# Attention's query staging moved one group earlier, with the third group staged in the opening part

**Trace summary.** How to read it: one execution, slowest core, us unless ns; L and a number is a source line. 1 busy time by engine, 2 the same in 40 slices (tenths; PEclk the granted TensorE clock), 3 DMA queues, 4 the chain that set the end, 5 groups by cost and what they waited for, 6 DMA issues and landing times. The chain is left out here.

```text
span 2654.8 us, 47277 instructions
## 1 busy us (share of the span) xinstructions
PE 2563.1 (97%) x18253; PEld 2485.1 (94%) x18253; DVE 1898.9 (72%) x2985; ACT 960.6 (36%) x1629; POOL 432.7 (16%) x288
## 2 busy tenths in 40 slices
PE   7999999999988999999999999999998899999998
PEld 6999999999957999999999999999977799999998
DVE  5797777635576778877758877496768858686685
ACT  4212112524243552221235223144537744243343
POOL 0000000400001420000015061001246637400002
PEclk9999999999998999999999999999999999999999
DMA  8455544422112244545443422234210032223232
GB/s 266 147 160 153 158 134 135 128 80 64 42 33 71 98 141 143 159 158 151 134 137 117 159 79 64 73 87 153 96 60 1 1 112 76 67 80 96 64 112 103
DMA packets 353398, 284.99 MB, mean 107 GB/s; under 512 B 30908, under 2 KB 313656, under 8 KB 353240
## 3 DMA queue, kind: packets, MB, share of 16 engines
q1 hardware_dynamic: 350616, 282.51, 34.6%
q10 hardware_dynamic: 2624, 0.33, 0.1%
HBM read 275.85 MB, written 4.98 MB: 106 GB/s over the span
## 5 line engine op out<-in xcount | busy, mean ns | idle before, releaser
L625 PE MATMUL ps<-h_hi,w_hi 128*128 128x320 f32 x2752 | 857.7, 312 | 6.2 <-DVE h_lo L809 4.2
L625 PE MATMUL ps<-h_hi,w_lo 128*128 128x320 f32 x2752 | 851.6, 309 | 0.0
L625 PE MATMUL ps<-h_lo,w_hi 128*128 128x320 f32 x2752 | 851.4, 309 | 0.0
L625 PEld LDWEIGHTS ps<-h_hi,w_hi 128*128 128x128 f32 x2752 | 517.7, 188 | 14.3 <-issue 9.5
L625 PEld LDWEIGHTS ps<-h_lo,w_hi 128*128 128x128 f32 x2752 | 517.8, 188 | 1.0 <-issue 0.5
L625 PEld LDWEIGHTS ps<-h_hi,w_lo 128*128 128x128 f32 x2752 | 517.5, 188 | 0.0
L591 ACT CAST w_hi<-w_raw 128x1024 fp32r<-128x1024 f32 x320 | 319.1, 1046 | 531.9 <-PE ps L625 511.3
L625 PE MATMUL ps<-hid_hi,w_hi 128*128 128x320 f32 x1408 | 437.2, 311 | 3.3 <-DVE hid_lo L1122 2.7
L600 DVE TENSOR_TENSOR w_lo<-w_raw,w_hi 128x1024 fp32r<-128x1024 f32 x320 | 429.5, 1383 | 13.2 <-ACT w_hi L591 8.8
L625 PE MATMUL ps<-hid_hi,w_lo 128*128 128x320 f32 x1408 | 435.1, 309 | 0.0
L625 PE MATMUL ps<-hid_lo,w_hi 128*128 128x320 f32 x1408 | 435.1, 309 | 0.0
(11 more groups left out here) (354 smaller groups left out, 3738.8 us busy)
## 6 DMA issues: line engine op xcount, KB each, us to landing
w_raw<-in_ffn_w_in_dram SPq DMA_DIRECT2D x176, 512.0 KB, 5.1
mod_raw<-in_mod_w_dram SPq DMA_DIRECT2D x64, 1024.0 KB, 5.1
w_raw<-in_ffn_w_out_dram SPq DMA_DIRECT2D x96, 512.0 KB, 4.3
w_raw<-in_even_w_in_dram SPq DMA_DIRECT2D x28, 512.0 KB, 4.3
w_raw<-in_ffn_w_out_dram SPq DMA_DIRECT2D x32, 384.0 KB, 5.7
mod_first<-in_mod_w_dram SPq DMA_DIRECT2D x4, 2048.0 KB, 14.5
w_raw<-in_even_w_out_dram SPq DMA_DIRECT2D x16, 512.0 KB, 4.3
w_raw<-in_odd_w_out_dram SPq DMA_DIRECT2D x16, 512.0 KB, 3.9
```

Source lines behind the costliest of these rows:

```text
L625: mm = nc.tensor.matmul(ps[:, 4 * s + 2 * n + b, 0:HALF], w[s][:, k, cols], tile_of(v, k)[:, b * HALF:(b + 1) * HALF], start=(first and k ...
```

**Starting point.**

| what | value |
|---|---|
| median of 3 runs | 2657.11 us (2656.37 to 2666.13) |
| profiled execution, its own time | 2656.58 us |
| span of the profiled execution | 2654.8 us |
| TensorE matmul busy | 2563.1 us, 97% |
| VectorE busy | 1898.9 us, 72% |
| ScalarE busy | 960.6 us, 36% |
| GpSimd busy | 432.7 us, 16% |
| attention, from the first query staging to the last staged query's first score product | 1974.8 to 2126.7 us of the span |

**Computes.**

```python
def one_block(qi):
    s = jnp.einsum('bqhgd,bkhd->bhgqk', qi, k, preferred_element_type=jnp.float32) * scale
    p = jax.nn.softmax(s, axis=-1).astype(v.dtype)
    return jnp.einsum('bhgqk,bkhd->bqhgd', p, v)
```

**Change tried.** Before, `stage(1)` came ahead of ScalarE's loop and in step 0 of VectorE's, and group g >= 2 was staged in step 4g - 7 on ScalarE and 4g - 6 on VectorE. Now group 2 is staged together with the opening: on ScalarE right behind `stage(1)`, on VectorE in step 1. Every group g >= 3 is staged in step 4g - 11 on ScalarE and 4g - 10 on VectorE, four steps sooner. The number of stagings, their size, the buffers and the waits inside `stage` are the same.

```diff
             for u in range(2):
                 exps(u)
             stage(1)
+            stage(2)
             for i in range(UNITS + 4):
                 if 0 <= i - 2 < UNITS:
                     evict(i - 2)
-                if i % 4 == 1 and i // 4 + 2 < len(GROUP_ORDER):
-                    stage(i // 4 + 2)
+                if i % 4 == 1 and i // 4 + 3 < len(GROUP_ORDER):
+                    stage(i // 4 + 3)
                 if i % 8 == 3 and i >= 11:
                     output((i - 11) // 8)
                 if i + 2 < UNITS:
@@ dve_attention
                     stage(1)
                 if i == 1:
                     dve_sin(dve, 9)
-                if i % 4 == 2 and i // 4 + 2 < len(GROUP_ORDER):
-                    stage(i // 4 + 2)
+                    stage(2)
+                if i % 4 == 2 and i // 4 + 3 < len(GROUP_ORDER):
+                    stage(i // 4 + 3)
                 if i % 8 == 4 and i >= 12:
                     output((i - 12) // 8)
```

**Outcome.** Change in run time: +0.14%.

| | before | after |
|---|---|---|
| median of 20 runs each | 2658.23 us (2656.05 to 2666.13) | 2661.86 us (2658.53 to 2666.05) |
| profiled execution, its own time | 2656.58 us | 2659.14 us |
| its span | 2654.8 us | 2657.3 us |
| first score product of attention | 1976.65 us | 1977.13 us |
| first product of the output projection | 2137.14 us | 2140.17 us |

The change makes the kernel slower by 0.14%: ratio 1.0014, 95% interval 1.0009 to 1.0020, which is 3.6 us (2.4 to 5.3). The forecast was 2656.5 us, 0.6 us faster. Of the 2.5 us between the two profiled spans, 2.55 us arise between the first score product of attention and the output projection; ahead of it the second trace is 0.48 us late, behind it 0.5 us early.

The account below looks back on a forecast made before the run. It held that no engine alone bounds attention, TensorE losing time to evictions and staged queries. Opening +2.2, removed waits -2 and tail -0.8 gave about -0.6 us: 2656.5 us, range 2653.5 to 2660.

Parts of the forecast that it names:

- the opening: Start of attention: third group's staging now stands ahead of VectorE's eviction, growing the opening by 1.8 to 2.7 us, entered as +2.2.
- order: Opening, VectorE: third group's staging, 2.70 us, moves ahead of the eviction; the fourth group's, 1.83 us, takes its old place.
- the four removed waits: Attention's rounds: four TensorE waits for staged queries, 0.72 us each, go; at most 2.9 us, counted as about 2 us gain.
- The tail: End of attention: one staging falls away on VectorE and ScalarE, giving back perhaps 0.5 to 1 us, entered as 0.8.
- The sum: Whole kernel: +2.2 for the opening, -2 for the waits, -0.8 for the tail, about -0.6 us or 0.02%.
- The range: Whole kernel time: 2653.5 to 2660 us around 2656.5; within 0.5% given chance 0.98.
- The other side: Attention: later opening delays exponentials and transposes, 0.72 us waits become longer ScalarE eviction waits; 2660 us, no separate chance.

**Why the prediction was wrong.**

It said 2656.5 us, 0.6 us faster, with 2660 us as the upper end. Twenty runs each gave 2661.86 us against 2658.23 us, 0.14% (3.6 us) slower; a repeat gave 0.11%.

- **The main cause of the loss is the opening.** VectorE computes the third group's low half ahead of its first eviction of transposed probabilities, and TensorE needs that eviction for its second set of transposes: it waited 3.93 us there in place of 1.26. With only the third group's staging moved the kernel was slower by 0.23% (interval 0.12 to 0.34%) and had this wait in full; with all the later groups moved and the opening left alone it took 2657.33 us, ratio 0.9992 (0.9983 to 1.0001), without the wait, against 2661.54 us for the whole change beside it. The forecast named this mechanism and priced it at 1.8 to 2.7 us, one staging, entered as 2.2. The wait itself cost 2.5 to 2.7 us in pairs of traces with like numbers of low-clock stretches, the upper end. By the medians the early staging cost more than its wait: 4.2 us between the change with and without it, and 6.4 us when it alone was added to the kernel before.

- **Neither order nor amount of VectorE's work alone sets the price of the wait.** The forecast argued by order: the staging now stands ahead of the eviction. Putting VectorE's staging back behind the first eviction restored the 1.26 us wait and made a new one of 2.51 us ahead of the third transposes, because two stagings (2.69 and 2.79 us) then stood ahead of the second eviction; the ratio was 1.0008 (0.9999 to 1.0017), which decides nothing. Before the change just one staging stood there, 2.70 us, without a wait for the second eviction.

- **The gain of the four removed waits was mis-sized by half.** TensorE had waited 0.72 us for staged queries once in each of the four rounds of attention. The forecast counted 2 us of at most 2.9. The waits did go, but the staging of another group stands at the same place of VectorE's order, with an eviction behind it, and TensorE now waits 0.51 us for that. A round in which TensorE's clock stayed at full speed went from 37.12 to 36.89 us: 0.23 us a round, 0.9 us in all.

- **The tail was right.** One staging fewer in the last round was put at 0.8 us; the wait of 1.97 us for ScalarE's eviction there became 1.02, 0.95 us.

- **The sum was therefore off in sign:** +2.65 - 0.9 - 0.95 = +0.8 us in place of -0.6. The gains were put at 2.8 us and measured 1.9, the opening at 2.2 and measured 2.65. By the medians of the runs side by side, which differ by 2.5 us, the gains alone brought 1.7 us and the opening's part, added to them, cost 4.2. So the step that failed is the weighing of these two: the gain was taken for the larger one, and the opening's delay is.

- **The rest no wait explains, and its cause is open in part.** It is 1.7 to 2.8 us, the measured 2.5 and 3.6 us less 0.8. The forecast counted nothing for TensorE's clock. Attention holds stretches of 3 to 4 us in which the granted clock is at its lower level; one in a round costs 1.6 to 1.8 us (38.66 against 36.89 us in one trace). The first trace of before has one in its rounds, all three traces of the change have two, and that one more makes up the difference between the first trace of each: 0.8 + 1.8 = 2.6 us, against 2.55 measured between the first score product and the output projection. But the early staging isn't what brings it, as far as the traces tell: with the opening left as before there were two as well (in an execution of 2659.22 us), and a trace of before whose execution took 2665.86 us has three from the rounds to the close.

- **Executions of one kernel differ by more than the change is worth.** In the five traced executions above 2661 us, one of them of the kernel before, the clock is already low for attention's first score products, which costs 1.65 us ahead of anything the change moves, and 519.0 to 520.0 us follow the start of the output projection in place of 517.2 to 518.7. Such long executions were unevenly spread: with the third group's move alone seven of eight took over 2664 us, of the kernel before, run beside it, 10 of 30 took over 2661 us, and with the later groups moved alone 11 of 11 took under 2659.3 us. That the opening's delay makes them more frequent would fit these counts; but the low clock that marks them stands ahead of that delay, and no run settles it. What decides after which wait the clock falls isn't settled either, since the like 1.97 us wait for ScalarE's eviction is followed by a low stretch at 2009.28 and by none at 2047.94. The Trainium skill, "TensorE: Matmul & The Clock Gate", section "What's actually happening", says that the throttle is released by recent activity and that where it changes varies from run to run; the difference of 9.3 us between two executions of one kernel agrees with the second, and no run here tests the first.

- **The range was too narrow.** It was built from waits of a single trace. The kernel before alone, unchanged, ranged from 2656.05 to 2666.13 us in 20 runs.

- **The other side** was described as a late opening with gains that turn into waits for ScalarE's eviction, ending at 2660 us. The late opening came; the gains turned into waits for VectorE's eviction instead (1.8 us in total before, 6.5 after, the opening's 2.67 among them), while those for ScalarE's fell from 12.8 to 11.9 us over the whole of attention, by about what the tail gave back.

**What to carry to other kernels.**

When each engine works through its own list in order, moving a piece of work one turn sooner can cost one full piece at the start, where the other engines have nothing else to do; here it cost 2.5 to 2.7 us. Look at what stands behind the piece in the first two steps, and begin the lead only later: with the first four groups staged as before and the others sooner, the opening's wait did not grow. A wait that a move removes is worth the distance to the next wait, here 0.72 - 0.51 = 0.21 us (0.23 measured over a round), and not its length. And when the sum of a change is below 1 us in 2660, low-clock stretches can decide the measured sign, so compare several executions, and traces of the same kind, before naming a cause.

**What the runs showed of the hardware.**

- Two VectorE instructions of 64x256 with two inputs took 0.85 us together beside an idle GpSimd, mostly 1.81 us in the rounds, where a GpSimd instruction had begun ahead of the second alone, and 2.3 to 2.8 us where one had begun ahead of each: the price of a staging can triple by where it is put. With two stagings next to each other all four instructions were dear (5.48 us in place of 1.7).
- The same kernel executed in 2656.58 and in 2665.86 us, with the same staging waits; the second has three more low-clock stretches in attention, and 5.4 of the 9.3 us lie there.
- The clock can already be low for attention's first score products (8.2 us in place of 6.5 from the first of them to the second staging wait's end). This was seen in the kernel before and in changed ones alike, in each of the five traced executions above 2661 us and in none of the four below 2660.
